# One signal of VectorE for two gathered expert rows, in a two-layer encoder step with a 13-slot ring

## The diff under test

For the items from the third on (`QUARTERED` is 2), the rows of `expert_u` that one tick takes are paired in order. Only the second row of a pair (or a last one without a partner) raises `s_free`, on its own slot. Whoever waits for the first row's slot now waits for the second row's signal. The counts that are waited for are worked out anew, as a slot now gets fewer signals. Items 0 and 1, and all signals of TensorE, are as they were.

```diff
+    RELEASED_BY = {}
+    for n in range(QUARTERED, ITEMS):
+        for tick in range(TICKS):
+            picked = u_at(n, tick)
+            for i in range(0, len(picked), 2):
+                RELEASED_BY.update((key, picked[i:i + 2][-1]) for key in picked[i:i + 2])
+    RELEASES = {}
+    for key in FETCHES:
+        if RELEASED_BY.get(key, key) == key:
+            RELEASES[key] = 1 + sum(AT[k] % RING == AT[key] % RING for k in RELEASES)
+
     def landed(engine, key):
         engine.wait_ge(s_row[AT[key] % RING], 16 * (AT[key] // RING + 1))
 
     def done(engine, key):
-        engine.wait_ge(s_free[AT[key] % RING], AT[key] // RING + 1)
+        by = RELEASED_BY.get(key, key)
+        engine.wait_ge(s_free[AT[by] % RING], RELEASES[by])
...
                 if at >= RING:
-                    pool.wait_ge(s_free[j], at // RING)
+                    done(pool, FETCHES[at - RING])
...
-                nc.vector.tensor_tensor_reduce(rows[:, j, :], rows[:, j, :], psH[:, :], 1.0, 0.0,
-                                               ALU.mult, ALU.add, dots[:, r:r + 1]).then_inc(s_free[j], 1)
+                last = nc.vector.tensor_tensor_reduce(rows[:, j, :], rows[:, j, :], psH[:, :], 1.0, 0.0,
+                                                      ALU.mult, ALU.add, dots[:, r:r + 1])
+                if ("u", n, r) in RELEASES:
+                    last.then_inc(s_free[j], 1)
```

## What the kernel has to compute

```python
def peer(h, w_q, sub_keys, expert_u, expert_v):
    t = h.reshape(T, D)
    q = (t @ w_q).reshape(T, PEER_HEADS, 2, PEER_DHALF)
    s = jnp.einsum('thpd,hpnd->thpn', q, sub_keys)
    ts, ti = lax.top_k(s, PEER_TOPK)
    cand_s = ...; cand_i = ...
    best_s, best_j = lax.top_k(cand_s, PEER_TOPK)
    ids = jnp.take_along_axis(cand_i, best_j, axis=-1)       # 8 heads x 16 experts a token
    gates = jax.nn.softmax(best_s, axis=-1)
    ...
    def expert_block(args):
        xb, idb, gtb = args
        act = jax.nn.gelu(jnp.einsum('td,thkd->thk', xb, expert_u[idb]), approximate=False)
        return jnp.einsum('thk,thkd->td', gtb * act, expert_v[idb])

def reference(...):
    for l in range(DEPTH):
        m, ... = mixer(rms_norm(xp, g_mix[l]), ...); xp = xp + m
        xp = xp + peer(rms_norm(xp, g_ffn[l]), w_q[l], sub_keys[l], expert_u[l], expert_v[l])
        ...                                                  # the same for xs
    y_prompt = rms_norm(xp, g_final)
```

## Where the time went without the edit

| what | before |
|---|---|
| time, median of 3 runs (lowest to highest) | 3352.39 us (3349.46 to 3356.09) |
| span of the profiled execution | 3345.7 us |
| busy: TensorE / VectorE / GpSimd / ScalarE | 2192.0 / 2166.7 / 2069.9 / 306.1 us |
| gathers by GpSimd | 1088 of `expert_u`, 1088 of `expert_v` |
| moved by DMA | 1201.37 MB, mean 359 GB/s |
| chain that ended last: DVE, POOL, issue, another core or an unknown queue, PE, DMA | 26%, 25%, 15%, 15%, 13%, 5% |

### One profiled run, no edit

One profiled execution on the slowest core, in us unless ns is written; L12 is line 12 of the kernel. 1 busy time (PEld: TensorE's weight loads), 2 busy tenths in 40 slices (PEclk: granted clock), 3 DMA queues, 4 the chain that ended last, 5 costly groups with the idle time before them and its releaser, 6 DMA issues.

```text
span 3345.7 us, 23941 instructions
## 1 busy us (share of the span) xinstructions
PE 2192.0 (66%) x7260; PEld 765.3 (23%) x7260; DVE 2166.7 (65%) x5654; ACT 306.1 (9%) x657; POOL 2069.9 (62%) x2196
## 2 busy tenths in 40 slices
PE   8366776557644774688955376657895627564498
PEld 6112322112212121123312122212331212110122
DVE  4868488758777767635387967864618797636500
ACT  3100111101000001010101000000010010000000
POOL 1565665666666665566665656666666665666665
PEclk9698888778877987789977687878997868776699
DMA  6799998999999999999998999999999999999998
GB/s 248 286 365 332 368 363 329 378 379 343 373 368 339 367 374 409 410 400 365 364 362 324 385 337 359 368 365 383 360 356 343 349 365 332 384 373 377 380 375 326
DMA packets 331693, 1201.37 MB, mean 359 GB/s; under 512 B 40999, under 2 KB 41385, under 8 KB 329516
## 3 DMA queue, kind: packets, MB, share of 16 engines
q0 software_dynamic: 313344, 1140.99, 89.8%
q1 hardware_dynamic: 16988, 49.42, 3.9%
q10 hardware_dynamic: 1232, 9.44, 0.7%
HBM read 1188.82 MB, written 10.87 MB: 359 GB/s over the span
## 4 chain that ended last, share of the span: by engine, by line
DVE 26%; POOL 25%; issue 15%; another core or an unknown queue 15%; PE 13%; DMA 5%; ACT 1%; DVEq 0%; ACTq 0%; POOLq 0%
POOL rows L691 25%; DVE rows L1732 11%; PE acc L1208 7%; DVE psB L1405 4%; DMA rows<-in_expert_v,idsT 2%; DMA rows<-in_expert_u,ids 2%; PE psB L1143 1%; DVE work L1493 1%; DVE work L1486 1%; DVE work L1483 1%; PE psA L1056 1%; DVE work L1527 1%; DVE work L1533 1%; DVE work L1539 1%
## 5 line engine op out<-in xcount | busy, mean ns | idle before, releaser
L1208 PE MATMUL acc<-rows,strip 128*32 128x512 f32 x4352 | 1394.8, 658 | 462.9 <-DMA rows<-in_expert_v,idsT 305.0
L1732 DVE CUSTOM_DVE_ANT_0 rows<-rows,psH 128x1024 f32<-128x1024 f32 x1088 | 1288.3, 1218 | 336.2 <-DMA rows<-in_expert_u,ids 227.6
L691 POOL DMA_INDIRECT rows<-in_expert_v,idsT x1088 | 1030.6, 947 | 619.6 <-issue 273.0
L691 POOL DMA_INDIRECT rows<-in_expert_u,ids x1088 | 1024.1, 941 | 604.0 <-issue 326.0
L1208 PEld LDWEIGHTS acc<-rows,strip 128*32 128x32 f32 x4352 | 338.7, 116 | 1431.8 <-issue 955.0
L1405 DVE SCALAR_TENSOR_TENSOR psB<-zbuf,chan,psB 128x128 f32<-128x128 f32 (+1 forms) x827 | 202.8, 328 | 21.3 <-DVE psB L1405 16.6
L999 PE MATMUL psA<-w_out_sb,hT 128*128 128x512 f32 x288 | 153.8, 680 | 47.2 <-issue 35.1
L1039 PE MATMUL psB<-w_in_sb,hT 128*128 128x512 f32 x288 | 143.8, 649 | 56.9 <-DVE hT L1386 31.1
L1143 PE MATMUL psB<-w_q_sb,hT 128*128 128x512 f32 x288 | 142.0, 643 | 57.9 <-issue 37.5
L1739 DVE TENSOR_TENSOR x_out<-acc,x_out 128x1024 f32<-128x1024 f32 x10 | 12.2, 1222 | 248.9 <-PE acc L1208 176.6
L1056 PE MATMUL psA<-w_in_sb,hT 128*128 128x512 f32 x288 | 141.5, 646 | 1.7 <-DVEq L1573 1.7
(11 more groups left out here) (227 smaller groups left out, 1403.9 us busy)
## 6 DMA issues: line engine op xcount, KB each, us to landing
rows<-in_expert_u,ids POOLq DMA_INDIRECT x1088
rows<-in_expert_v,idsT POOLq DMA_INDIRECT x1088
w_in_sb<-in_w_in SPq DMA_DIRECT2D x4, 2176.0 KB, 30.7
w_out_sb<-in_w_out SPq DMA_DIRECT2D x2, 4096.0 KB, 18.6
w_q_sb<-in_w_q SPq DMA_DIRECT2D x2, 4096.0 KB
x_out<-x_mid SPq DMA_DIRECT2D x10, 512.0 KB
w_in_sb<-in_w_in ACTq DMA_DIRECT2D x2, 2176.0 KB, 22.8
x_mid<-x_mix SPq DMA_DIRECT2D x8, 512.0 KB
```

What stands on the lines that cost most here:

```text
L691: nc.gpsimd.indirect_dma_start(out=rows[:, j, :], out_offset=None, in_=table[:, :], in_offset=bass.IndirectOffsetOnAxis(ap=index, axis=0))\
L1208: last = nc.tensor.matmul(acc[LS * a:LS * (a + 1), half:half + 512], strip[:, first:first + LS], rows[:, at % RING, half:half + 512], star ...
L1732: nc.vector.tensor_tensor_reduce(rows[:, j, :], rows[:, j, :], psH[:, :], 1.0, 0.0, ALU.mult, ALU.add, dots[:, r:r + 1]).then_inc(s_free[j ...
```

## Measured

The edit hardly moved the run time (+0.19%).

| | before | after |
|---|---|---|
| time, median of 20 runs each (lowest to highest) | 3354.78 us (3345.39 to 3364.18) | 3360.40 us (3349.33 to 3367.39) |
| ratio, 95% interval | | 1.0019 (1.0010 to 1.0028) |
| span of the profiled execution | 3345.7 us | 3353.2 us |

What follows compares the result with a forecast made beforehand. It took busy DMA engines and GpSimd's issue of 2,176 gathers to share the limit. Of 141 us gross delay one sixth, 24 us, stayed, less a few us for saved signals: 3372 us, range 3346 to 3402 us.

Steps and rivals of the forecast that it cites:

- The direction and the mechanism: First-row slots of VectorE pairs come free at least one `take_row` later, about 1.28 us; slower had chance 0.60.
- The size: Whole kernel: 141 us gross of later gathers, one sixth left, 24 us, less a few us for signals; forecast 3372 us.
- the 110: GpSimd's waits: of 288, some 220 in paired items, about half, 110, for a pair's first row, each 1.28 us later.
- The share that reaches the end: Of 141 us gross delay of GpSimd's gathers, an estimated one sixth, 24 us, reaches the end.
- The other half of the reason: Where the DMA queue is full, a gather issued 1.3 us later still finds other rows ahead of it.
- The signals saved: About half of VectorE's signals for the paired items go; this was to give back a few us.
- The strongest way to the other side: Full DMA queue swallows the delay, VectorE's rows follow 0.02 us faster on 416 rows: 3344 us; faster had chance 0.15.

Runs made afterwards that it cites:

- groups of four: Against the kernel before: up to four `expert_u` rows of one tick share one signal on the last, instead of pairs; 3345.62 us, ratio 1.0042.

## Looking back

### Why the prediction missed the size

The main cause, stated outright: GpSimd must wait for the second row of a pair before it may refill the first row's slot, and it is this later release that makes the kernel slower by 0.19% (interval 0.10% to 0.28%), not anything about the signals. With all signals of VectorE kept and only the wait late the kernel was slower by 0.18%; with groups of four by 0.42%, and by 0.48% with all signals kept; and when the 194 slots that are refilled soon after they come free were waited for on time again, and 370 others late, the loss was gone (ratio 0.9978). That last kernel was 0.22% faster than the one before the change, which nothing here explains, so an effect of 0.2% in one kernel alone would not have settled the cause.

**The direction and the mechanism** were right: a slot comes free at least one `take_row` later, for which the prediction took 1.28 us, and some gathers start later for it.

**The size was three times too large.** The prediction was 3372 us from a kernel of 3352.39 us, 20 us slower; measured were 6.4 us. It took 110 first rows that GpSimd waits for, times 1.28 us, 141 us gross, and left one sixth of that. The step that failed is the 110. The profile put 245 of GpSimd's waits, 373.9 us, down to a releaser without a name, and the prediction read most of these as VectorE's, from a single gather at 2073.38 us that started 0.23 us after a VectorE row. But 13 places back in the order of the gathers stands a row of `expert_v`, which TensorE took: row 60 of item 5, both counted from 0. Its four matmuls are these, in the timeline before:

```profile
2059.81 1.90 PE L1208 MATMUL acc<-rows,strip 128*32 128x512 f32 x4
```

They end at 2061.71 us by the profile, but the signal is recorded at 2073.12 us, 0.26 us ahead of the gather. The VectorE row beside it was a coincidence. Matched with the row whose slot it takes, 211 of the 245 waits, 328.2 us of the 373.9 us, are for a row of `expert_v`, and so for TensorE. When only TensorE's waits were paired, the nameless waits fell from 245 to 165, with all signals kept (222 to 260 in the traces that leave TensorE alone). Of the paired rows of VectorE only 55 were waited for before, not 220, and 26 of them, not 110, were first rows. Counting also the gathers that did not wait before but start too early for a second row, the trace of before gives 61 gathers and 54 us gross in place of 141 us.

**The share that reaches the end**, one sixth by estimate, was near: 6.4 us of 54 us is one eighth. No number stood behind the sixth, so that it came near is in part luck. Its reason was only half seen. The wait mostly moves: at first rows GpSimd waited 43.1 us more, at second rows 33.6 us less, as the second row's slot is free by then. What is left is 9.5 us, near the 6.4 us of the time, though single executions scatter by several us in this sum. The other half of the reason, that a full DMA queue hides a late gather, was tried by no run. With the waits of TensorE paired instead, no loss came at all: the ratio was 0.9999 with all signals and 0.9986 with one for two.

**The signals saved** were to give back a few us. They gave nothing: where one row follows another at once, the next one started 1.200 us after the start of a first row before the change (332 cases) and 1.198 us after it, now without a signal (339 cases), and putting the signals back left the time where it was. Both means are of two kinds of spacing, about 1.14 us and 1.28 us, in nearly the same mix; the prediction's 1.28 us was the longer kind. The strongest way to the other side, a full DMA queue that swallows the delay and faster rows on VectorE, 3344 us, did not come: the 0.02 us a row that it took for a missing signal is shown by no run, and 0.002 us was measured.

### What to carry to other kernels

Before a wait is priced, match it with what it waits for by the program's own order (here the row 13 places back in the ring) and do not guess the owner of a nameless wait from one neighbour in the timeline. When a release is put off, price only the consumers that come inside the delay, and take off the wait that they no longer have at the next release. A signal itself cost VectorE nothing measurable here, so thinning them wins nothing; where they have to be thinned for another reason, a late wait was free on the slots that had slack.

### What the hardware did that was not expected

Signals can arrive long after the end that the profile gives. In the trace of before 975 signals of TensorE's rows of `expert_v` are recorded within the span; 782 of them came more than 0.3 us after the recorded end of the row's last matmul, half of all more than 5.2 us after it. The Trainium skill, Perfetto Trace Analysis, "Tensor Engine Instruction (MATMUL, LD_WEIGHTS)", says that a matmul's end in the profile is an estimate and not an observation. The nameless waits agree with that: the profile finds no end of an instruction at the signal's time. Whether the matmuls ended late or their signals were held up, no run here separates.

VectorE's signals were late too, which was the greater surprise. Of 505 recorded ones of `take_row`, 359 came at most 0.3 us after its end (mostly 0.012 us), and 146 later, up to 9.7 us. Such a stretch in the timeline of before:

```profile
1757.55 0.08 DVE L1732 DVE_READ_ACCUMULATOR2_ANT dots<- 128x1 f32 x1 [0.18 <-issue]
...
1761.04 0.08 DVE L1732 DVE_READ_ACCUMULATOR2_ANT dots<- 128x1 f32 x1 [0.88 <-issue]
...
1767.61 0.94 POOL L691 DMA_INDIRECT rows<-in_expert_u,ids  x1 [1.44 <-remote]
1770.40 0.94 POOL L691 DMA_INDIRECT rows<-in_expert_u,ids  x1 [1.85 <-remote]
1770.87 0.18 DVE L1413 COPY ubuf<-ubuf 128x30 f32<-128x30 f32 x1 [8.22 <-remote]
```

The gathers at 1767.61 us and 1770.40 us take the slots of the rows that ended at 1757.63 us and 1761.12 us. The signals are recorded at 1767.35 us and 1770.14 us, 9.7 us and 9.0 us late, and each gather starts 0.26 us after its signal. The Trainium skill, Perfetto Trace Analysis, "DVE / Act Engine Instruction (TENSOR_ADD, Activation, etc)", has the reported end as the moment when the engine pushes its signal, which then still has to spread to all engines; in this trace up to 9.7 us lie between that end and the recorded signal. What holds them up was not tried and stays open.
